# Eight of the 24 expert loads of a group on ScalarE's own DMA queue

### Which function is being tuned?

```python
def expert_block(args):
    xb, e = args
    return (jax.nn.silu(xb @ w1[e]) * (xb @ w3[e])) @ w2[e]

yr = lax.map(expert_block, (xr, blk_e)).reshape(rows, d)
y = jax.ops.segment_sum(yr * row_w[:, None], row_tok, num_segments=t)
```

### What was edited?

In the groups 1 to 7 of each layer, loads 12 to 19 (the second four of w3 and the first four of w2) are left out of SyncE's list. ScalarE issues them on its own hardware queue, in that order, right after its exponential of w1's results; each keeps its slot, its source, its wait on `slot_free` and its semaphore of landing. SyncE goes from load 11 of a group to load 20. Group 0 stays as it was.

```diff
--- before.py
+++ after.py
@@ -52,6 +52,7 @@
 NPB = 3
 ROWS_IN, ROWS_OUT = SLOT // D_EXPERT, SLOT // D
 CHECK = 4
+ACT_TURNS = range(RING, RING + 2 * QUAD)
 MEM_SQUARES, MEM_NORM, MEM_TURN, MEM_KEYS, MEM_VALUES = 2, 3, 5, 6, 7
 
 
@@ -444,6 +445,8 @@
 
                 def quad_turns(q, first, last=PER_QUAD):
                     for j in range(first, last):
+                        if q > 0 and j in ACT_TURNS:
+                            continue
                         at = quad_at(q, j)
                         sp.wait_ge(slot_free, l * PER_LAYER + q * PER_QUAD + (at + 1))
                         sp.dma_start(slot_k(at, 1, SLOT), quad_source(l, q, j)).then_inc(landed[at % RING], 16)
@@ -648,7 +651,7 @@
                     last = nc.scalar.activation(wide[:, c:c + 2, :], b2, ACT.Ln, scale=1.0 / A_DV, bias=stat[:, 8:9])
                 last.then_inc(copied["act"], 1)
 
-            def experts_round(S, wait_w1, rd, look, fresh):
+            def experts_round(S, wait_w1, rd, look, fresh, issue=None):
 
                 def copy_xt(k):
                     act.wait_ge(S["gathered"], k * 2 - 1)
@@ -658,6 +661,8 @@
                     copy_xt(rd + 1)
                 wait_w1(act)
                 nc.scalar.activation(act_e, bank[2][:, :], ACT.Exp, scale=-1.0).then_inc(S["e_made"], 1)
+                if issue is not None:
+                    issue()
                 if look:
                     copy_xt(rd + 2)
                 act.wait_ge(S["selw_turned"], rd + 1)
@@ -785,9 +790,14 @@
                                     experts_round(more_r, lambda e: e.wait_ge(more_free, rd * PER_QUAD + (RING + KD)),
                                                   rd, False, True)
                             act.reg_add(more, more, (PASSES - 1) * QUADS)
+                    def issue():
+                        for j in ACT_TURNS:
+                            act.wait_ge(slot_free, l * PER_LAYER + q * PER_QUAD + (Q_BASE + j + 1))
+                            act.dma_start(slot_k(j, 1, SLOT), quad_source(l, q, j)).then_inc(landed[j % RING], 16)
+
                     base = l * PER_LAYER + q * PER_QUAD
                     experts_round(S, lambda e: e.wait_ge(slot_free, base + (quad_at(q, KD - 1) + 1 + RING)),
-                                  l * QUADS + q, looks_ahead(q), q == CHECK)
+                                  l * QUADS + q, looks_ahead(q), q == CHECK, issue if q > 0 else None)
                 norm(l + 1, 0, x, h)
```

### What does the profiler show before the change?

The page is one execution under the profiler, slowest core; times in us unless marked ns, Lnnn a source line. Parts: engine busy times, 40 slices in busy tenths (PEclk is TensorE's granted clock), DMA queues, the critical chain, the costliest instruction groups (busy, mean ns, idle before and its releaser), DMA issues.

```text
span 1786.3 us, 17789 instructions
## 1 busy us (share of the span) xinstructions
PE 1430.3 (80%) x7428; PEld 888.3 (50%) x7428; DVE 538.1 (30%) x1016; ACT 222.2 (12%) x512; POOL 31.6 (2%) x47
## 2 busy tenths in 40 slices
PE   5999999986966767587689999999777675766665
PEld 5887688744431314143258867886443331333221
DVE  4134555433212311211122354643332112211222
ACT  2123410011000000000011234000200000000000
POOL 2000000000000000000000000000000000000000
PEclk9999999986987988898889999999868888888788
DMA  9743236055999999999994322340848999999996
GB/s 320 254 121 93 71 110 216 8 225 199 364 422 421 421 421 414 422 421 422 420 358 135 106 83 77 118 188 1 363 165 371 421 421 421 412 422 421 422 421 256
DMA packets 138085, 506.60 MB, mean 284 GB/s; under 512 B 8592, under 2 KB 80080, under 8 KB 88592
## 3 DMA queue, kind: packets, MB, share of 16 engines
q1 hardware_dynamic: 134288, 492.98, 70.3%
q0 software_dynamic: 2864, 9.25, 1.6%
q10 hardware_dynamic: 848, 3.15, 0.5%
HBM read 504.30 MB, written 1.05 MB: 283 GB/s over the span
## 4 chain that ended last, share of the span: by engine, by line
PE 55%; DMA 36%; DVE 3%; SPq 2%; issue 2%; ACT 1%; POOL 0%; DVEq 0%; ACTq 0%; POOLq 0%
DMA ring<-in_w_dram 35%; PE bank L1297 26%; PE bank L1485 6%; PE bank L1525 4%; PE bank L1303 4%; PE bank L1588 3%; PE bank L1454 2%; PE bank L1408 2%; SPq L449 2%; PE bank L1445 1%; PE bank L1418 1%; DMA k<-in_w_xkv_dram 1%; PE bank L1404 1%; PE bank L1627 1%; PE bank L1281 1%
## 5 line engine op out<-in xcount | busy, mean ns | idle before, releaser
L1485 PE MATMUL bank<-ring,v 128*32 128x512 f32 x1936 | 299.7, 764 | 204.3 <-DMA ring<-in_w_dram 198.1
L1297 PE MATMUL bank<-hT,ring 128*128 128x256 f32 (+1 forms) x1536 | 345.5, 386 | 3.7 <-ACT hT L588 3.6
L1297 PEld LDWEIGHTS bank<-hT,ring 128*128 128x128 f32 (+1 forms) x1536 | 294.6, 192 | 54.9 <-issue 5.8
L1485 PEld LDWEIGHTS bank<-ring,v 128*32 128x32 f32 x1936 | 80.9, 136 | 410.5 <-issue 406.3
L1525 PE MATMUL bank<-ring,probT 128*32 128x512 f32 x1024 | 136.6, 652 | 50.0 <-DMA ring<-in_w_dram 41.8
L1454 PE MATMUL bank<-v,h 128*128 128x128 f32 x512 | 124.5, 407 | 13.9 <-issue 11.9
L1454 PEld LDWEIGHTS bank<-v,h 128*128 128x128 f32 x512 | 120.8, 329 | 27.9 <-issue 25.6
L1525 PEld LDWEIGHTS bank<-ring,probT 128*32 128x32 f32 x1024 | 38.5, 118 | 136.4 <-issue 125.9
L1054 DVE TENSOR_TENSOR prob<-bank,prob 128x512 f32<-128x512 f32 x16 | 11.1, 692 | 213.2 <-PE bank L1485 213.2
L1058 DVE COPY q<-bank 128x512 f32<-128x512 f32 x16 | 11.1, 692 | 190.3 <-PE bank L1525 190.3
L1047 DVE TENSOR_SCALAR prob<-prob 128x512 f32<-128x512 f32 x16 | 6.8, 427 | 187.3 <-ACT prob L660 187.3
(11 more groups left out here) (242 smaller groups left out, 1273.2 us busy)
## 6 DMA issues: line engine op xcount, KB each, us to landing
ring<-in_w_dram SPq DMA_DIRECT2D x370, 1024.0 KB, 19.1
ring<-in_w_in_dram SPq DMA_DIRECT2D x52, 1024.0 KB, 11.5
ring<-in_w_branch_dram SPq DMA_DIRECT2D x8, 1024.0 KB, 5.5
ring<-in_w_out_dram SPq DMA_DIRECT2D x8, 1024.0 KB, 5.0
k<-in_w_xkv_dram POOLq DMA_DIRECT2D x4, 1024.0 KB, 16.1
ring<-in_w_branch_dram SPq DMA_DIRECT2D x8, 512.0 KB, 3.5
k<-in_w_dram SPq DMA_DIRECT2D x4, 1024.0 KB, 8.1
shared<-in_w_dram SPq DMA_DIRECT2D x4, 1024.0 KB, 12.0
```

The lines of the kernel that those rows point to most:

```text
L1297: last = nc.tensor.matmul(dst, w[:, k, cols], src[:, k, :], start=k == 0, stop=k == kn - 1)
L1485: last = nc.tensor.matmul(bank[2 + m][e * CAP:(e + 1) * CAP, :], xt[:, k, e * CAP:(e + 1) * CAP], ws[e][:, r * D_EXPERT:(r + 1) * D_EXPERT ...
```

### How long did it take before?

| | |
|---|---|
| time, median of 3 runs | 1788.03 us (1785.06 to 1788.39) |
| profiled execution, its own time | 1788.17 us |
| its span in the profile | 1786.3 us |
| PE busy | 1430.3 us, 80% |
| DVE busy | 538.1 us, 30% |
| ACT busy | 222.2 us, 12% |
| DMA queue q1 (SyncE), share of the 16 engines | 70.3%, 492.98 MB |
| DMA queue q10 (ScalarE) | 0.5%, 3.15 MB |
| chain that ended last | PE 55%, DMA 36%, DVE 3%, SyncE's queue 2% |

### Faster or slower?

The kernel now needs 1.8% more time.

The time rose from 1786.55 to 1817.39 us (medians of four runs each; 1781.96 to 1788.39 before, 1813.89 to 1820.16 after). The ratio is 1.0176, with a 95% interval of 1.0148 to 1.0203. The profiled execution took 1813.89 us, span 1812.1; it is the shortest of the four, so the traces explain 25.8 us of the 30.8.

What follows compares the result with a forecast made beforehand. The prediction took the stream of weights to bound the expert stage. Two layer ends at 7.3 us each gave 14.6 us, with almost nothing for gaps: 1802 us, range 1786 to 1820.

Steps and rivals of the forecast that it cites:

- The stage is bound by the stream of weights, and the change saves no bytes: Expert stage: weights stream at 421 GB/s, DMA share 1.01; bytes stay, so only gaps or landing order can change.
- Two queues share evenly: Last group of a layer: assumed even sharing lands w2's last four at about 38 us, first four at 40 or 41.
- the rival, service nearly in order of issue: Expert loads: w2's first four still land first, tails stay, 1788 us; chance of the same time 0.27.
- This costs 7.3 us at the end of each layer: Last group: 3.64 us (w2's first part) plus 3.63 us (pair before the last) also follow the last landing.
- In the middle of a layer this costs nothing: Middle groups: the changed landing order costs 0, as PE has its 5 to 6 us pause elsewhere and the stream continues.
- no gap or well under 1 us a group: Expert stream: ScalarE issues about 6 us after a landing, next weights land at 10.1, leaving 4 us to start a transfer.

### Why was the prediction wrong in its size, though right in its direction?

The forecast was 14.6 us of loss, all of it at the ends of the two layers; the medians differ by 30.8 us. The main cause of the slowdown is that ScalarE's queue and SyncE's share the DMA engines evenly, so the expert loads no longer land in the order in which PE needs them. PE then finds several landed parts at once, uses them late, and frees their slots late. With eight of 24 loads on the second queue and also issued late, the kernel went from 1786.55 to 1817.39 us. With the same late issue but all loads on SyncE's queue it took 1795.85 us, ratio 1.0048; with only w2's first four loads on ScalarE's queue, and none issued late, 1804.38 us, ratio 1.0102.

- *The stage is bound by the stream of weights, and the change saves no bytes.* Right. Stretches of 60 us without a dip moved 419 to 422 GB/s with one queue and 420 to 422 with two. So there was nothing to gain. The Trainium skill, page "DMA: Bandwidth & Descriptors", section "Issuing engines are not separate DMA queues", says that loads issued from several engines run on the same 16 DMA engines and that only issuing time is saved; the trace agrees, and with 0.43 us per issue by SyncE against 2.5 us of transfer for a load at 421 GB/s, issuing time was no limit.
- *Two queues share evenly, so in the last group w2's first four loads are in no sooner than its last four, at 40 or 41 us against 38 us after w1.* Right but for 1 or 2 us, and the rival, service nearly in order of issue, did not come. In 10 us of the last group one queue moved 2.07 MB and the other 2.08 MB; both halves were in 39 to 40 us after w1 (1748.2 to 1787.4 and 1787.7), and PE did 64 w2 matmuls after the last landing where it had done 16.
- *This costs 7.3 us at the end of each layer.* Right: 7.2 and 6.5 us by the traces. With only the last group of each layer put back on SyncE the kernel took 1805.66 us, 11.7 us less than with the full change.
- *In the middle of a layer this costs nothing, and there is no gap or well under 1 us a group.* This is the step that failed, and it is the missing half of the loss: from group 1 to the last landing the expert stages took 7.2 and 6.6 us more. The price was that of an ordinary group, where PE starts w1 as soon as it lands, and there it held: stretches of 60 us without these holes moved 420 to 422 GB/s. But the tokens of group 4 (q = 4, the fifth) are gathered only after group 3 is added up, so its w1 waits for a chain of PE work. In the kernel before, in layer 1, group 3's last w2 product started at 1528.01 us with the last landing, and the first freed slots were refilled after w1's first half, at 1555.43, 27.4 us on. The 12 slots hold 12 x 1.05 MB / 421 GB/s = 30 us of stream, and a dip to 358 GB/s shows how little was left. The change added twice to these 27.4 us. The whole w2 product now follows the landing (9.86 us instead of 6.36 before the sum), which is 3.5 us. And ScalarE refills the slots only after its exponential of all of w1's results, not after w1's first half, one half product (some 3.5 us) later. Together it was 34.3 us (1538.74 to 1573.05), more than the ring holds. The stream fell to 113 and 139 GB/s for 4 us each there, to 129 and 33 in layer 0, and again in the next group.
- Which of the two matters: with the late issue alone, all loads on SyncE's queue, 8 us were lost, most of it in holes of group 4. With groups 3 and 7 put back on SyncE the kernel took 1797.18 us, 8.5 us less than with group 7 alone, and the hole of group 4 in layer 1 was 2.7 us instead of 5.6, although group 4 was still issued late; with group 4 alone put back it took 1806.5 us, with a hole of 2.3 us. Neither is harmless, and they add up at the same place.

Not settled: the traces account for 25.8 us, the difference of the medians is 30.8. The other executions of the changed kernel were 3 to 6 us longer than the profiled one, and no trace shows where.

### What carries over to other kernels?

When a ring of buffers is used in a fixed order and the DMA engines are full, keep its loads on one queue: here a second queue added no bytes per second, and it handed each queue half the rate, so what was needed first no longer landed first. Look for the place with the least slack, a group without lookahead or the last one, and price a change there: ring depth divided by the stream's rate (here 30 us) against the time from the last landing until freed slots are refilled (here 27.4 us before and 34.3 after). A slot should also be refilled when it falls free, not when some other engine comes by.

### What did the hardware show that I had not expected?

All three splits that were tried hurt, not only the one with the most loads: w3's second four alone on ScalarE's queue, after the exponential, took 1809.77 us, more than w2's first four alone (1804.38 us) and not much less than all eight (1817.39 us). In these two, w3's second four came late (the last of them 24.15 and 30.37 us from issue to landing at the end of layer 1), since w2's loads shared the engines with them. Issuing a 1 MB load cost ScalarE 0.44 us in the median and 1.08 at most, where SyncE's median is 0.43; eight issues in a row took 3.72 to 4.97 us, so the loads already in flight held ScalarE up by little.
